# Cached sequences: value pages in a ring of six groups in place of four

### Which function is being tuned?

```python
def full(c):
    past = cache_kv[page_table, :, c].reshape(Bd, past_len, N_KV, HEAD_DIM)
    return jnp.concatenate([past, rows[:, :, c]], axis=1)
...
o_s = select_attend(q, qpos, idx, kb, vb, slopes)            # kb, vb: full(2), full(3) in blocks of 64 rows
o_w = window_dense(q, qpos, sh['kw'], sh['vw'], sh['kpos'], slopes)
o = gates[0] * o_c + gates[1] * o_s + gates[2] * o_w
```

### What does the change do?

The value pages of sequences 0 to 6 are counted as groups n = 4 b + g, and group n lies in place n % 6. Four of the places are the old area of 16 pages, and two more are in memory that is free while cached sequences are worked. GpSimd asks for group n when TensorE has used group n - 6, which is two groups earlier than before; the groups 4 and 5 are asked for once the prompt's attention is done (`p_out`). Each place has a semaphore of its own. Sequences 0 and 7 are loaded as before.

```diff
+        VG = [vpg[:, 4 * r:4 * r + 4, :] for r in range(NGRP)] + [area(GF, 13696, 4, 256), area(SF, 6656, 4, 256)]
...
-        V_loaded = [sem(f"V_loaded{g}") for g in range(NGRP)]
+        V_loaded = [sem(f"V_loaded{r}") for r in range(6)]
...
+        def load_values(eng, n):
+
+            r = n % 6
+            if n < 6:
+                eng.wait_ge(m["p_out"], KT)
+            else:
+                eng.wait_ge(m["V_used"], n - 5)
+            _, ns = nc.values_load_multi_w_load_instructions(ptrow[0:1, 4 * n:4 * n + 4], engines=[eng.engine], min_val=0,
+                                                             max_val=NPOOL - 1)
+            for k, page in enumerate(ns):
+                src = cache[bass.ds(page, 1), :, 3, :, :].rearrange("a t g d -> t (a g d)")
+                eng.dma_start(VG[r][:, k, :], src).then_inc(V_loaded[r], 16)
...
-            for b in range(1, NB - 1):
-                for g in range(NGRP):
-                    pool.wait_ge(m["V_used"], NGRP * (b - 1) + g + 1)
-                    load_group(pool, b, g, 3, vpg, V_loaded[g])
+            for n in range(NGRP, NGRP * (NB - 1)):
+                load_values(pool, n)
...
                 for g in range(NGRP):
-                    page = vpg if b < NB - 1 else kpg
+                    n = NGRP * b + g
+                    page = VG[n % 6] if b < NB - 1 else kpg[:, 4 * g:4 * g + 4, :]
...
-                        pe.wait_ge(V_loaded[g], 64 * b)
+                        pe.wait_ge(V_loaded[n % 6], 64 * (n // 6 + n % 6 // 4))
...
-                        mm = value(0, 7 + k, P, page[:, k, :], last=k == NPAGE - 1)
+                        mm = value(0, 7 + k, P, page[:, k - 4 * g, :], last=k == NPAGE - 1)
```

### What did one profiled run look like?

The page is one execution under the profiler, slowest core; times in us unless marked ns, Lnnn a source line. Parts: engine busy times, 40 slices in busy tenths (PEclk is TensorE's granted clock), DMA queues, the critical chain, the costliest instruction groups (busy, mean ns, idle before and its releaser), DMA issues.

```text
span 1665.2 us, 29697 instructions
## 1 busy us (share of the span) xinstructions
PE 1587.5 (95%) x10651; PEld 1471.2 (88%) x10651; DVE 1007.7 (61%) x1899; ACT 619.6 (37%) x867; POOL 259.4 (16%) x286
## 2 busy tenths in 40 slices
PE   8999999899999499999999999999988888999997
PEld 7999999777777499999999999999755658999997
DVE  6666455699921476665554666544875655766654
ACT  5333334333333343333334333333653443433322
POOL 0000004367675000000001000000324440000000
PEclk9999999899999699999999999999799999999999
DMA  5445456255553534444485444445318873344343
GB/s 191 151 151 189 142 169 236 86 166 153 158 153 114 242 123 161 145 146 136 154 244 172 148 150 143 139 163 164 125 54 265 274 245 128 138 145 148 130 152 101
DMA packets 93280, 266.19 MB, mean 160 GB/s; under 512 B 12376, under 2 KB 61913, under 8 KB 77943
## 3 DMA queue, kind: packets, MB, share of 16 engines
q1 hardware_dynamic: 85655, 233.14, 41.8%
q0 software_dynamic: 7216, 27.73, 4.8%
q10 hardware_dynamic: 320, 4.19, 1.1%
HBM read 261.35 MB, written 12.64 MB: 165 GB/s over the span
## 4 chain that ended last, share of the span: by engine, by line
PE 88%; DMA 3%; DVE 2%; issue 2%; ACT 1%; SPq 1%; POOLq 1%; POOL 0%; DVEq 0%; ACTq 0%
PE PSA L587 26%; PE PSA L588 26%; PE PSA L589 26%; DMA W<-in_w_pw 2%; PE PSA L948 2%; PE PSA L856 1%; PE PSA L896 1%; DMA G_f<-in_cache_kv 1%; PE PSA L916 1%; PE PSA L865 1%; PE PSA L883 1%; PE PSA L705 1%; PE PSA L704 1%; POOLq L355 1%; PE PSA L736 0%
## 5 line engine op out<-in xcount | busy, mean ns | idle before, releaser
L587 PE MATMUL PSA<-H_f32r,S_f32r 128*128 128x320 f32 (+1 forms) x1888 | 603.1, 319 | 33.5 <-DVE S_f32r L1423 18.8
L588 PE MATMUL PSA<-H_f32r,S_f32r 128*128 128x320 f32 (+1 forms) x1952 | 624.3, 320 | 0.0
L589 PE MATMUL PSA<-H_f32r,S_f32r 128*128 128x320 f32 (+1 forms) x1888 | 598.8, 317 | 0.0
L1423 DVE TENSOR_TENSOR S_f32r<-W,S_f32r 128x2048 fp32r<-128x2048 f32 (+1 forms) x177 | 362.7, 2049 | 129.4 <-ACT S_f32r L1081 121.9
L1081 ACT ACTIVATE S_f32r<-W 128x2048 fp32r<-128x2048 f32 (+1 forms) x177 | 303.3, 1714 | 275.1 <-PE PSA L589 251.6
L587 PEld LDWEIGHTS PSA<-H_f32r,S_f32r 128*128 128x128 f32 x1888 | 362.9, 192 | 40.1 <-DVE S_f32r L1423 18.4
L588 PEld LDWEIGHTS PSA<-H_f32r,S_f32r 128*128 128x128 f32 x1952 | 374.8, 192 | 6.7
L589 PEld LDWEIGHTS PSA<-H_f32r,S_f32r 128*128 128x128 f32 x1888 | 362.5, 192 | 3.8
L588 PE MATMUL PSA<-G_f32r,S_f32r 128*128 128x320 f32 (+1 forms) x832 | 270.0, 324 | 0.0
L587 PE MATMUL PSA<-G_f32r,S_f32r 128*128 128x320 f32 x704 | 218.0, 310 | 0.0
L589 PE MATMUL PSA<-G_f32r,S_f32r 128*128 128x320 f32 x704 | 217.5, 309 | 0.0
(11 more groups left out here) (256 smaller groups left out, 1449.5 us busy)
## 6 DMA issues: line engine op xcount, KB each, us to landing
W<-in_w_up SPq DMA_DIRECT2D x87, 1024.0 KB, 4.8
W<-in_w_down SPq DMA_DIRECT2D x64, 704.0 KB, 4.1
G_f<-in_cache_cmp SPq DMA_DIRECT2D x224, 128.0 KB, 2.3
W<-in_w_pw SPq DMA_DIRECT2D x12, 1024.0 KB, 5.6
G_f<-in_cache_kv POOLq DMA_DIRECT2D x96, 128.0 KB, 4.4
G_f<-in_cache_keys SPq DMA_DIRECT2D x64, 128.0 KB, 3.3
W<-in_win_cache SPq DMA_DIRECT2D x16, 512.0 KB, 7.8
S_f<-in_cache_keys SPq DMA_DIRECT2D x64, 128.0 KB, 2.6
```

Source lines behind the costliest of these rows:

```text
L587: pe.matmul(out, w[0], x[0], start=start, stop=False)
L588: pe.matmul(out, w[0], x[1], start=False, stop=False)
L589: return pe.matmul(out, w[1], x[0], start=False, stop=stop)
L1423: dve.tensor_tensor(lo, raw, hi, ALU.subtract).then_inc(m["lo_ready"], 1)
```

### What were the times without the change?

| | |
|---|---|
| median of three runs | 1666.93 us (1665.25 to 1667.81) |
| profiled execution | 1666.83 us, span 1665.2 us |
| TensorE busy | 1587.5 us, 95% of the span |
| VectorE busy | 1007.7 us, 61% |
| ScalarE busy | 619.6 us, 37% |
| GpSimd busy | 259.4 us, 16% |
| queue of GpSimd's DMAs | 27.73 MB, 4.8% of the 16 engines' span |
| queue of SyncE's DMAs | 233.14 MB, 41.8% |

### Did it help?

New time over old: 0.9895, so faster.

The changed kernel takes 1648.27 us (median of four runs, 1646.07 to 1649.99) against 1666.09 us before (median of four, the three runs of the table and one more, 1662.70 to 1667.81): ratio 0.9895, 95% interval 0.9874 to 0.9915. The profiled executions have spans of 1665.2 and 1646.1 us, 19.1 us apart. TensorE's busy time fell with it, from 1587.5 to 1577.8 us, although the work is the same; VectorE (1007.2 us), ScalarE (619.5 us) and GpSimd (259.2 us) hardly moved, and the bytes of both DMA queues not at all.

The account below looks back on a forecast made before the run. TensorE and the value pages were taken to bind the stretch by turns; 19.1 us of long-iteration excess less 3 us given back made 16 us saved, so 1651 us was predicted, range 1646 to 1659.

Parts of the forecast that it names:

- The bound: Page scores of sequences 1 to 7: TensorE and value pages bind by turns; every second iteration takes 20.70 to 22.30, not 15.20 us.
- the 21.8 us: Requests for a sequence's four value groups, 1257.09 to 1271.97 us, plus 6.87 us landing; claimed to exceed a 15.2 us iteration.
- The gain: Three long iterations' excess over 15.20 us, all on the path: 19.1 us, to go by asking each group two groups earlier.
- The term that was mis-sized: Six iterations: late pages from full DMA engines and GpSimd with almost nothing to spare, 0.5 us or so each; 3 us off.
- This margin: Steady state: a sequence's last two groups asked for within about 7.5 us of the previous one's first use, over 15 us to land.
- The opposite outcome: Full DMA engines delay key and window loads and GpSimd's requests: period stays 18.4 us, crowding costs 2 us, 1669 us; slower 0.02.

### Why was the prediction right, and what it mis-sized?

**The bound.** The prediction said that every second iteration waits for value pages, because GpSimd may ask for them only when TensorE has released their places, and that 14.9 us of requests and 6.87 us of landing do not fit into a 15.2 us iteration. That held. With the same ring of four and the same bytes, but two neighbouring pages in each request and so half the requests, the iterations fell to 15.19 to 15.42 us and the kernel to 1649.29 us: the string of requests behind the release was the long part, and not the moving of the bytes. What the 21.8 us should be held against is not the iteration, though, but the time from the release of a sequence's first group, at 1257.09 us, to where TensorE wants the last group of the next sequence, 17.2 us later (10.06 us into an iteration, as in a short one). The 4.6 us by which they exceed that are close to the 4.3 us that TensorE waited; 15.2 us would give 6.6. Only every second iteration waits because the stop lets GpSimd catch up: it asked for the pages of sequence 2 right behind those of sequence 1, and stood idle 8.62 us before it could ask for the next.

**The gain.** It took the excess of the three long iterations over the short ones, 19.1 us, as what lies on the path. The stretch of six iterations went from 110.25 to 91.16 us, 19.09 us less, and TensorE has no wait for a value page left in it. Main cause of the measured outcome: each group is asked for two groups earlier at every sequence, so that requests and landing end before TensorE is there. With the two groups asked for ahead of the stretch (the head start), but no earlier requests after them, the kernel took 1663.76 us, a ratio of 1.0003 (0.9985 to 1.0020) to the kernel before, which took 1664.01 us beside it; with the earlier requests, but no head start, it took 1656.15 us and kept one long iteration of 20.81 us, that of sequence 1. The earlier requests carry the gain, 13.5 of the 19.1 us by the profiled stretches, and the head start adds the first 5.6 us. GpSimd has at most 0.43 us to spare per iteration with six places, so it can hold a lead but hardly gain one. That it got its lead from TensorE's one stop, where the head start was missing, is argued and not tested: GpSimd asked for one group after another from then on, without a wait for a release, and its last request for sequence 2 ended 7.5 us before TensorE's use.

**The term that was mis-sized.** The prediction took 3 us off, about 0.5 us in each of six iterations, for pages that come late through full DMA engines and a GpSimd without slack. That measured 0: the six iterations take 15.19 or 15.20 us, at a DMA share of 0.94 to 1.03 in five of them. Both observations behind the term were right and neither costs anything. The last group of sequence 2 is asked for by 1281.78 us (GpSimd's row starts at 1279.46 and lasts 2.32) and its matmuls (L960, L948 before) start at 1291.08 us:

```profile
1291.08 1.09 PE L960 MATMUL PSA<-S_f,G_f 128*64 128x128 f32 x16
```

The 9.3 us between hold the landing; at sequences 1 to 5 it is 8.8 to 9.3 us, and a value page lands in 7.9 us at most. At sequence 6 it is about 7.6 us, an estimate from a row of 64 matmuls in equal parts, and its last pages land within 5.1 us. This margin is thinner than the prediction had it, which allowed the last two groups over 15 us to land. With 16 us predicted, 19.1 us between the profiled executions and 17.8 us between the medians, the forecast was 1.8 to 3.1 us short, and the 3 us account for all of it.

**Reading the wait.** The wait records of TensorE before (in brackets) give less than 19.1 us:

```profile
1275.67 1.09 PE L948 MATMUL PSA<-G_f 128*64 128x128 f32 x16 [2.62 <-DMA G_f<-in_cache_kv]
1278.88 1.97 PE L948 MATMUL PSA<-G_f 128*64 128x128 f32 x16 [1.70 <-DMA G_f<-in_cache_kv]
1313.10 1.09 PE L948 MATMUL PSA<-G_f 128*64 128x128 f32 x16 [2.55 <-DMA G_f<-in_cache_kv]
1315.76 1.95 PE L948 MATMUL PSA<-G_f 128*64 128x128 f32 x16 [1.14 <-DMA G_f<-in_cache_kv]
1349.12 1.22 PE L948 MATMUL PSA<-G_f 128*64 128x128 f32 x16 [2.69 <-DMA G_f<-in_cache_kv]
1352.28 1.98 PE L948 MATMUL PSA<-G_f 128*64 128x128 f32 x16 [1.21 <-DMA G_f<-in_cache_kv]
```

The three long iterations have 4.3, 3.7 and 3.9 us of them, 11.9 us. TensorE's own busy time adds to them: it was 17.63, 16.53 and 17.57 us in them against 14.62 us in a short one, 7.9 us together (95.58 - 87.72 in the whole stretch), the same work at a granted clock of 0.84 to 0.92. The two make 19.8 us; 0.7 us of it comes back, since the short waits for ScalarE, 0.57 us in a short iteration, are fewer in the long ones. Taking the difference of whole iterations, and not the sum of the waits, found both parts. Where the wait records alone are summed, 38% of this gain is missed.

**The opposite outcome** that was named, the full DMA engines putting the wait on keys and windows, did not come. In the busiest stretch before (1264.2 to 1286.5 us) the engines moved 326 GB/s at a share of 0.98; after, 305 to 343 GB/s over five iterations, and no engine waits for a key or a window. A share near 1 did not say that the next transfer would be late.

The Trainium skill's page Perfetto Trace Analysis, section Optimization Strategy, says that the same gap repeating on the engine that should be saturated can mean that memory is short for the next tile, and points to buffer count and tile sizes. The traces agree: the gap that came back at every second sequence went with two more places. But the requests cut in half all but removed it as well, with no place added, so such a gap names the cycle from release to landing and not yet which part of it to shorten. The Trainium skill's page DMA: Bandwidth & Descriptors, section Anatomy of one DMA, calls the generation of descriptors for GpSimd's DMAs a small, variable cost. No run here measures that generation by itself; but four requests of 128 KB keep GpSimd busy 2.32 us, and with the reading of the page numbers a group takes 3.7 us, which four times over was most of the cycle, so in a string of requests GpSimd's share is not small here.

### What carries over to other kernels?

For a ring of buffers, add up the whole way from a release to the data: all requests that the issuing engine makes in order behind it, then the landing, and compare that with the time from that release to the use of the last group asked for (here 21.8 against 17.2 us with four places). Extra places pay while that sum is larger (the fifth place took away most of the waiting here, the sixth the rest; no wait for a page is left that a seventh could remove), and fewer, larger requests shorten the same sum. Size the gain by whole iterations with and without the wait, since a wait on TensorE can cost more than its own length.

### What did the runs show of the hardware?

A wait can slow what comes after it. Before the change, TensorE waited 2.62 us and, 1.51 us of work later, 1.70 us. The granted clock in the windows of that place (same columns as above):

```profile
1273.05:1275.67 2.62, 0.00 (x1) 0.01 (x1) 0.60 (x4) 0.00 (x0) 1.42 (x3) 1.00 1.07 358
1275.67:1277.18 1.51, 1.51 (x18) 1.15 (x18) 0.00 (x0) 0.00 (x0) 0.73 (x2) 1.00 1.07 347
1277.18:1278.88 1.70, 0.00 (x0) 0.00 (x0) 0.00 (x0) 0.28 (x1) 0.68 (x2) 0.82 1.05 340
1278.88:1280.85 1.97, 1.97 (x17) 1.64 (x17) 0.00 (x0) 0.00 (x0) 1.47 (x3) 0.50 0.99 316
...
1282.70:1284.20 1.50, 1.50 (x8) 1.20 (x7) 0.61 (x4) 0.86 (x2) 1.34 (x3) 0.50 1.07 374
1284.20:1286.52 2.32, 1.96 (x12) 1.47 (x12) 1.92 (x6) 1.62 (x4) 0.95 (x2) 0.81 0.99 345
```

In the second wait the granted clock falls from 1.00, the level of 2.4 GHz, to 0.50, that of 1.2 GHz, and stays there until after 1284.2 us; the 16 matmuls of a value group take 1.97 us in place of 1.09. These two waits, 4.32 us, made the iteration 7.1 us longer. With the ring of six and no head start a single wait of 2.43 us ended in the same way:

```profile
1277.89:1280.32 2.43, 0.00 (x0) 0.00 (x0) 0.49 (x3) 0.00 (x0) 1.58 (x3) 0.92 1.06 351
1280.32:1282.30 1.98, 1.98 (x17) 1.65 (x17) 0.00 (x0) 0.00 (x0) 0.57 (x2) 0.50 1.04 343
```

But with the head start alone a wait of 2.71 us, with another of 0.45 us after it, left the clock at 1.00 and cost 3.46 us; and the single waits of 1.26, 1.20, 0.40 and 1.50 us with a ring of five left it at 1.00 too and made their iterations longer by 1.32, 1.27, 0.47 and 1.56 us. So in these traces a wait of some 2.5 us cost about its own length (3.46 us for the two, 3.16 us) or more than twice that (5.6 us for 2.43 us), and the wait's length alone does not tell which.

A request of 256 KB kept GpSimd busy 0.72 us (1.44 us for two), one of 128 KB 0.54 us: twice the bytes cost a third more, so of these two sizes the cost goes mostly by the request.
